# A two-block model with a delta rule, a mixture of experts and two hybrid layers: order of the delta rule's filler work, and the hand-over from the experts to the layers

## The diff under test

In the delta rule, a modulation product is cut in two halves of four k-steps; the halves run after a level's second product, or ahead of the state update for the first two tiles, in the bank of the outputs or of the values. The value and state work of the old tile's second chunk follows the second products of levels 1 and 2 whole. VectorE's output, decay and query work moves behind the level's own work. At the end of the experts, each tile's six rows are read back in two DMAs of three rows, and TensorE starts on the first three; GpSimd drains ahead of the final norm's roots. The first layer's vectors are loaded by the experts' block, the unit matrix is copied by VectorE into a buffer that lives on, and the roots of the first layer's norm for three of four tiles are computed there too, by ScalarE and GpSimd.

```diff
-    def pe(self, bank):
+    def pe(self, bank, half):
 
         n, pe, depth, width = self.product.n, self.nc.tensor, len(self.slots), self.COLS // self.GROUPS
         w, cond = self.slots[n % depth], self.parts[n][1]
-        pe.wait_ge(self.loaded[n % depth].sem, 16 * (n // depth + 1))
-        if n >= 1:
-            pe.wait_ge(self.copied.sem, n)
-        for k in range(KD):
+        if half == 0:
+            pe.wait_ge(self.loaded[n % depth].sem, 16 * (n // depth + 1))
+            if n >= 1:
+                pe.wait_ge(self.copied.sem, n)
+        for k in range(half * KD // 2, (half + 1) * KD // 2):
             for g in range(self.GROUPS):
                 mm = pe.matmul(bank[32 * g:32 * g + 1, 0:width], cond[:, k:k + 1], w[:, k, g * width:(g + 1) * width],
                                start=k == 0, stop=k == KD - 1)
-        mm.then_inc(self.product.sem, self.product.up())
+        if half == 1:
+            mm.then_inc(self.product.sem, self.product.up())
...
-        def later_levels(s):
-            return (1, 2, 3, 4) if s < 2 else (2, 3, 4)
+        BEFORE_STATE = 0
+
+        def later_halves(s):
+
+            if s == 0:
+                return {BEFORE_STATE: (0, 1), 1: (0,), 2: (1,), 3: (0,), 4: (1,), 5: (0, 1)}
+            shared = {2: (0, 1), 3: (0,), 4: (1,), 5: (0, 1)}
+            return {BEFORE_STATE: (0, 1), **shared} if s == 1 else shared
+
+        def later_copies(s):
+            return sum(halves.count(1) for at, halves in later_halves(s).items() if at != BEFORE_STATE)
...
-            if d == 0:
-                pe_.wait_ge(later.copied.sem, later.product.n)
...
-            if d == 0 and l in later_levels(s):
-                later.pe(PS[:, TB, :])
...
+        def later_bank(s):
+            return PS[:, OB if s < NCT else VB, :]
+
+        def later_pe(s, at):
+            for half in later_halves(s).get(at, ()):
+                later.pe(later_bank(s), half)
+
         def value_pe(s, n):
             if vn_mm.n:
                 pe_.wait_ge(vn_ev.sem, vn_mm.n)
+            pe_.wait_ge(later.copied.sem, later.product.n)
...
-                    cfturn_pe()
+                    cfturn_pe((0, 1))
+                    later_pe(s + 1, BEFORE_STATE)
+                    cfturn_pe((2, 3))
                     pe_.wait_ge(cfturn.copied.sem, NT)
                 if old:
                     value_pe(s, 0)
@@ -1043,31 +1060,26 @@
                     pe_.wait_ge(cf_silu.sem, NT)
                     for k in (4, 5):
                         heads_turn_pe(k)
+                if old and new:
+                    later_pe(s + 1, BEFORE_STATE)
                 if old:
                     state_pe(s, 0)
                 if not new:
                     for k in (6, 7):
                         heads_turn_pe(k)
-                if new:
-                    for d in range(2):
-                        first_pe(s + 1, 1, d)
-                if old:
                     value_pe(s, 1)
-                if new:
-                    for d in range(2):
-                        second_pe(s + 1, 1, d)
-                    for d in range(2):
-                        first_pe(s + 1, 2, d)
-                if old:
                     state_pe(s, 1)
                 if new:
-                    for d in range(2):
-                        second_pe(s + 1, 2, d)
-                    for l in range(3, INV):
+                    for l in range(1, INV):
                         for d in range(2):
                             first_pe(s + 1, l, d)
                         for d in range(2):
                             second_pe(s + 1, l, d)
+                        if old and l == 1:
+                            value_pe(s, 1)
+                        if old and l == 2:
+                            state_pe(s, 1)
+                        later_pe(s + 1, l)
                     keys_pe(s + 1)
...
+                if new and BEFORE_STATE in later_halves(s + 1):
+                    later.act(later_bank(s + 1))
                 if s < 0:
                     cf_square_act()
+                    cf_root_act()
                 if not new:
                     for k in range(4, KD):
                         heads_out_act(k)
                 if old:
                     value_act(s, 1)
                 if new:
-                    for _ in later_levels(s + 1)[:-2]:
-                        later.act(PS[:, TB, :])
                     scaled_keys_act(s + 1, kg, egc, kg_r)
-                    later.act(PS[:, TB, :])
+                    later.act(later_bank(s + 1))
                     scaled_keys_act(s + 1, kd[(s + 1) % 2], ekd, kd_r)
-                    later.act(PS[:, TB, :])
+                    for _ in range(later_copies(s + 1) - 1):
+                        later.act(later_bank(s + 1))
                     if s == LAST - 1:
                         cf_silu_act()
                     keys_act(s + 1)
-                    if s < 0:
-                        cf_root_act()
...
                     state_dve(s, 0)
-                    if with_out(s):
-                        out_dve(s, 0)
-                    if s < LAST:
-                        decay_dve(s, 1)
-                    else:
-                        head_sums_dve((1, 2))
+                if not new:
+                    out_dve(s, 0)
+                    head_sums_dve((1, 2))
+                    out_dve(s, 1)
                 if new:
-                    for d in range(2):
-                        first_dve(s + 1, 1, d)
-                    if with_out(s + 1):
-                        query_dve(s + 1)
-                    for d in range(2):
-                        second_dve(s + 1, 1, d)
-                    for d in range(2):
-                        first_dve(s + 1, 2, d)
-                if old:
-                    if s < LAST:
-                        state_dve(s, 1)
-                    if with_out(s):
-                        out_dve(s, 1)
-                if new:
-                    for d in range(2):
-                        second_dve(s + 1, 2, d)
-                    for l in range(3, INV):
+                    for l in range(1, INV):
                         for d in range(2):
                             first_dve(s + 1, l, d)
+                        if old and l == 1 and with_out(s):
+                            out_dve(s, 0)
                         for d in range(2):
                             second_dve(s + 1, l, d)
+                        if old and l == 1:
+                            decay_dve(s, 1)
+                        if old and l == 2:
+                            state_dve(s, 1)
+                        if old and l == 3 and with_out(s):
+                            out_dve(s, 1)
+                        if l == 4 and with_out(s + 1):
+                            query_dve(s + 1)
...
-        y_loaded = [sig(f"y_loaded{t}") for t in range(NT)]
+        Y_CUT = 3
+        y_low, y_high = [sig(f"y_low{t}") for t in range(NT)], [sig(f"y_high{t}") for t in range(NT)]
...
+            for dst, src in first_vectors:
+                sp.dma_start(dst, src).then_inc(vectors_loaded.sem, vectors_loaded.up(16))
             sp.wait_ge(y_all.sem, 1)
             rows = y_rows.rearrange("(t p k) d -> t p k d", p=P, k=8)
             for t in range(NT):
-                sp.dma_start(yk[t], rows[t, :, 0:TOP6, :]).then_inc(y_loaded[t].sem, y_loaded[t].up(16))
+                sp.dma_start(yk[t][:, 0:Y_CUT, :], rows[t, :, 0:Y_CUT, :]).then_inc(y_low[t].sem, y_low[t].up(16))
+                sp.dma_start(yk[t][:, Y_CUT:TOP6, :], rows[t, :, Y_CUT:TOP6, :]).then_inc(y_high[t].sem, y_high[t].up(16))
             sp.dma_start(tile_dst, tile_src).then_inc(tile_loaded.sem, tile_loaded.up(16))
 
         def combine_pe():
             pe_.wait_ge(diags.sem, NT * N_PE)
             for t in range(NT):
-                pe_.wait_ge(y_loaded[t].sem, 16)
-                for half in range(2):
-                    for k in range(N_PE):
-                        mm = pe_.matmul(PS[:, 2 * t + half, :], diag[t][k], yk[t][:, k, half * 512:(half + 1) * 512], start=k == 0, stop=k == N_PE - 1)
-                    mm.then_inc(sum_mm.sem, sum_mm.up())
+                for ks, landed in ((range(Y_CUT), y_low[t]), (range(Y_CUT, N_PE), y_high[t])):
+                    pe_.wait_ge(landed.sem, 16)
+                    for half in range(2):
+                        for k in ks:
+                            mm = pe_.matmul(PS[:, 2 * t + half, :], diag[t][k], yk[t][:, k, half * 512:(half + 1) * 512], start=k == 0, stop=k == N_PE - 1)
+                        if k == N_PE - 1:
+                            mm.then_inc(sum_mm.sem, sum_mm.up())
...
+            dve_.tensor_copy(unit[:, :], ident).then_inc(own_v.sem, own_v.up())
...
-                dve_.wait_ge(y_loaded[t].sem, 16)
+                dve_.wait_ge(y_high[t].sem, 16)
...
+            def next_square(t):
+                act_.wait_ge(final_s.sem, t + 1)
```

(70 more changed lines are left out.)

## What the kernel has to compute

```python
def gated_delta_chunked(q, k, v, g, beta, s0):          # chunks of 64 tokens
    ...
    lmat = jnp.where(tri_strict, jnp.einsum('nbhik,nbhjk->nbhij', kb, kc) * decay, 0.0)
    tinv = lax.linalg.triangular_solve(eye + lmat, jnp.broadcast_to(eye, lmat.shape), left_side=True, lower=True, unit_diagonal=True)
    u = jnp.einsum('nbhij,nbhjv->nbhiv', tinv, vc * bc[..., None])
    w = jnp.einsum('nbhij,nbhjk->nbhik', tinv, kb * jnp.exp(gc)[..., None])
    ...
    def step(s, inp):
        u_i, w_i, a_i, qd_i, kd_i, gl_i = inp
        v_new = u_i - jnp.einsum('bhck,bhkv->bhcv', w_i, s)
        o = jnp.einsum('bhck,bhkv->bhcv', qd_i, s) + jnp.einsum('bhij,bhjv->bhiv', a_i, v_new)
        s = s * gl_i[..., None, None] + jnp.einsum('bhck,bhcv->bhkv', kd_i, v_new)
        return s, o

# first block, end
    x = x + gt2 * moe_ffn(...)        # shared expert + 6 weighted rows for each token
    return rmsnorm(x, g_final)
# second block, start of each layer
    mod = (cond @ mod_w + mod_b)[:, None, :]
    h = rms_norm(x, attn_pre_g) * (1.0 + scale1) + shift1
    proj = h @ w_in
```

## The kernel as it stood

| | before |
|---|---|
| time, median of 3 runs | 2912.46 us (2912.31 to 2913.62) |
| the profiled execution's own time | 2916.26 us |
| its span in the profile | 2914.4 us |
| TensorE busy | 2692.6 us (92%) |
| VectorE busy | 1340.5 us (46%) |
| ScalarE busy | 673.8 us (23%) |
| GpSimd busy | 246.4 us (8%) |
| TensorE clock granted, mean | 0.971 |

### Its profile

One profiled execution on the slowest core, in us unless ns is written; L12 is line 12 of the kernel. 1 busy time (PEld: TensorE's weight loads), 2 busy tenths in 40 slices (PEclk: granted clock), 3 DMA queues, 4 the chain that ended last, 5 costly groups with the idle time before them and its releaser, 6 DMA issues.

```text
span 2914.4 us, 38634 instructions
## 1 busy us (share of the span) xinstructions
PE 2692.6 (92%) x15523; PEld 1737.6 (60%) x15523; DVE 1340.5 (46%) x2777; ACT 673.8 (23%) x1531; POOL 246.4 (8%) x365
## 2 busy tenths in 40 slices
PE   5999888989998989869999999999999999999998
PEld 3545777554433333334466568888854665688887
DVE  2735556452121111254755577744448455533443
ACT  2134332021111111122332433310123314333000
POOL 0000000001111111112110011100012100000000
PEclk9999999999999999979999999999999999999999
DMA  6103543169999999562102036532231111222320
GB/s 239 58 30 124 197 176 139 52 242 352 396 395 406 407 403 392 231 265 75 45 30 87 30 130 222 195 121 89 73 114 36 38 59 34 82 87 87 109 87 29
DMA packets 145945, 463.49 MB, mean 159 GB/s; under 512 B 15294, under 2 KB 28636, under 8 KB 120424
## 3 DMA queue, kind: packets, MB, share of 16 engines
q1 hardware_dynamic: 125604, 409.90, 37.0%
q0 software_dynamic: 18912, 50.36, 4.6%
q10 hardware_dynamic: 1251, 0.77, 0.1%
HBM read 454.61 MB, written 26.28 MB: 165 GB/s over the span
## 4 chain that ended last, share of the span: by engine, by line
PE 47%; DVE 6%; ACT 1%; issue 1%; POOL 0%; DVEq 0%; ACTq 0%; POOLq 0%
PE ps_l L2668 40%; PE ps_l L3190 2%; DVE pT_notsel_l L3167 1%; DVE small_l L3165 1%; PE ps_l L76 1%; PE ps_l L3398 1%; DVE pT_notsel_l L3157 1%; DVE small_l L3516 1%; PE ps_l L3226 0%; PE ps_l L3856 0%; PE ps_l L3272 0%; PE ps_l L159 0%; PE ps_l L2852 0%; PE ps_l L3497 0%; DVE work_l L3530 0%
## 5 line engine op out<-in xcount | busy, mean ns | idle before, releaser
L2158 PE MATMUL ps_m<-w_m,gatheredT_m 128*64 128x512 f32 (+1 forms) x816 | 300.3, 631 | 35.2 <-issue 33.7
L2668 PE MATMUL ps_l<-ring_l,hT_l 128*128 128x256 f32 (+3 forms) x960 | 313.2, 469 | 0.0
L2668 PE MATMUL ps_l<-early,hT_l 128*128 128x512 f32 (+1 forms) x576 | 261.6, 593 | 6.6 <-ACT hT_l L2859 3.0
L2668 PEld LDWEIGHTS ps_l<-ring_l,hT_l 128*128 128x128 f32 x960 | 174.5, 190 | 104.1 <-issue 83.2
L2158 PEld LDWEIGHTS ps_m<-w_m,gatheredT_m 128*64 128x64 f32 (+1 forms) x816 | 106.0, 162 | 166.9 <-issue 164.7
L2668 PE MATMUL ps_l<-hT_l,ring_l 128*128 128x256 f32 (+1 forms) x704 | 179.9, 405 | 0.9 <-ACT arena_l L3747 0.9
L2276 DVE TENSOR_TENSOR silu_m<-silu_m,ps_m 128x256 f32<-128x256 f32 x42 | 17.7, 421 | 338.1 <-ACT silu_m L2228 315.9
L369 PE MATMUL ps_a<-arena_a,ring_a 128*128 128x512 f32 (+2 forms) x496 | 169.0, 517 | 0.9 <-DVE arena_a L516 0.9
L2668 PE MATMUL ps_l<-ring_l,arena_l 128*128 128x256 f32 x768 | 169.1, 379 | 0.7 <-ACT arena_l L168 0.7
L2668 PEld LDWEIGHTS ps_l<-early,hT_l 128*128 128x128 f32 x576 | 105.1, 194 | 106.7 <-issue 96.6
L2668 PEld LDWEIGHTS ps_l<-ring_l,arena_l 128*128 128x128 f32 x768 | 145.8, 190 | 21.4 <-ACT arena_l L168 1.6
(11 more groups left out here) (627 smaller groups left out, 4203.4 us busy)
## 6 DMA issues: line engine op xcount, KB each, us to landing
w_m<-in_exp_w_gate SPq DMA_DIRECT2D x49, 1024.0 KB
w_m<-in_exp_w_up SPq DMA_DIRECT2D x49, 1024.0 KB
w_m<-in_exp_w_down SPq DMA_DIRECT2D x49, 1024.0 KB, 12.5
ring_l<-in_mlp_w SPq DMA_DIRECT2D x22, 2048.0 KB, 7.7
ring_a<-in_mod_w SPq DMA_DIRECT2D x12, 2048.0 KB, 9.5
pT_notsel_l<-in_mod_w POOLq DMA_DIRECT2D x24, 1024.0 KB, 5.7
early<-in_mlp_w SPq DMA_DIRECT2D x10, 2048.0 KB, 8.2
ring_a<-in_w_mod SPq DMA_DIRECT2D x9, 2048.0 KB, 9.2
```

The lines of the kernel that those rows point to most:

```text
L2158: mm = pe_.matmul(PS[h * rows:(h + 1) * rows, 2, :], hg[s % 2][:, k, h * rows:(h + 1) * rows], gu_w[w][:, k, :, :], start=k == 0, stop=k = ...
L2668: mm = pe_.matmul(out, lhsT, rhs, start=start, stop=stop, **group)
```

## On the chip

Change in run time: -1.0%.

| | before | after |
|---|---|---|
| time, median of 4 runs | 2913.04 us (2912.31 to 2913.65) | 2885.2 us (2878.39 to 2891.15) |
| ratio | | 0.9899 (95%: 0.9883 to 0.9914) |
| the profiled execution's own time | 2916.26 us | 2878.39 us |
| its span | 2914.4 us | 2876.4 us |
| clock granted, mean | 0.971 | 0.976 |

The kernel is 27.8 us faster. Its four runs lie 13 us apart, and the profiled one is the fastest. The clock granted was 0.976 and 0.974 in the two faster runs, 0.971 in the two slower. The 14 runs of before beside the first experiments lay 12 us apart too (2907.68 to 2919.66).

What follows compares the result with a forecast made beforehand. Where the change acts, the kernel was taken to be bound by chains through TensorE, not transfers. Terms 16 + 3 + 3 + 3 = 25 us off 2912.5 gave 2888 us, range 2875 to 2900.

Steps and rivals of the forecast that it cites:

- the place, on which the forecast rested: Delta rule: modulation products stand mid-chain while TensorE waits after each level; a product costs 1.93 us, the coverable wait 0.54 us.
- Idle time removed, forecast 16 us: Delta rule: TensorE loses about 16 of 24.9 us of idle ahead of the levels' first products and the modulation products.
- The work itself stays, only moved: Delta rule: the 33.8 us of modulation products stay the same work, only moved to where TensorE's waits are.
- A pause read rightly: Delta rule: one modulation product stood 1.57 us, released by nothing recorded; read as its weight tile still on the way.
- The way to end slower: Delta rule: products bunch at levels 2 to 5; most of 20 waiting 2.5 us for tiles adds 50 us, giving 2937 us.
- Hand-over, forecast 3 + 3 + 3 us: Seam from experts to layers: half-tile read-back 3 us, norm roots and vectors kept across 3 us, early GpSimd drain 3 us.
- the forecast's 16 and 9: 16 us from TensorE idle in the delta rule; 3 + 3 + 3 us from read-back, prologue and drain at the hand-over.

Runs made afterwards that it cites:

- the first experiments: Follow-up runs timed beside the kernel before; listed first are the delta rule's part of the change alone, 2898.81 us, and the hand-over's part alone, 2900.91 us.
- three traces of the old code: Kernel before (2913.04 us), and kernel before with the hand-over's part alone (2900.91 us) or the early drain alone (2906.73 us); delta rule 253.2, 248.5, 247.3 us.
- The other two traces of the old delta code: Kernel before with the hand-over's part of the change alone, 2900.91 us, and kernel before with the early GpSimd drain alone, 2906.73 us.
- the four traces of kernels with halves and spread: Whole change, 2885.2 us; changed kernel with products back in mid-level, 2885.47; kernel before with delta rule's part alone, 2898.81, or products' new schedule alone, 2901.4.

## Afterwards

### Why the prediction was right, and where its sum was not

- **Outcome.** 2888 us was forecast (2875 to 2900) and 2885.2 us measured, 27.8 us less than before where 25 was forecast. The main cause is the new schedule of the modulation products in the delta rule: cut in halves, spread over the tile and put behind a level's second products, they take away TensorE's waits for weight tiles (6.1 us before, none after) and most of those for transposes (14.8 us before, 4.7 with this schedule alone, none with the whole change). With this schedule alone the kernel took 2901.4 us beside 2914.7, and its delta rule 230.5 us in the trace, against 249.7 in the mean of three traces of the old code. The new order of VectorE, values and state took it on to 224.4 (mean of two). The new hand-over gave 12 us more in its stages, and 12 us (8 to 18) when it was run alone.
- **Which part of the schedule does most is not shown.** With the halves, the spread and the new order kept and the products alone put back between a level's two products, the delta rule took 232.0 us in its trace, and the kernel 2885.5 us, where the whole change takes 2885.2. So the place, on which the forecast rested, is worth 6 to 9 us of a stage and nothing that the kernel's times show. Halves and spread alone, with the old place and the old order, were not run.
- **Idle time removed, forecast 16 us: near.** TensorE's idle time in the delta rule fell from 38.8 to 24.1 us, by 14.7. The forecast was read from the waits ahead of the levels' first products and of the modulation products. Over the whole delta rule these fell from 29.6 to 6.4 us; 8.0 us came up instead ahead of the second products.
- **"The work itself stays, only moved": the step that failed.** The same 4818 matmuls took 201.6 us of busy time where they had taken 214.5. The forecast put this at nothing. Of these 12.9 us, 6.2 are in the levels' first products (41.5 to 35.3 us). A level's group of them lasted 1.47 us with the wait for the second direction's transpose inside it, and 1.36 of that counts as busy; without the wait it is 1.15. So waits of some 5 us stood in the busy time (24 such groups). The rest goes with the clock. The granted clock of the stretch rose from 0.94 to 0.98: read microsecond by microsecond, TensorE was at the lower of its two levels (1.2 and 2.4 GHz) for 30.7 us before and for 6.8 after. One such piece of the kernel before, with the keys' products in it, and the same products at the full clock after:

```profile
422.80:431.80 9.00, 8.39 (x120) 8.00 (x118) 3.82 (x6) 2.48 (x9) 0.00 (x0) 0.50 0.27 100
424.71 3.68 PE L974 MATMUL ps_a<-arena_a 64*128 64x64 f32 x32 [0.61 <-DVE arena_a L1175]
...
477.31 2.00 PE L981 MATMUL ps_a<-arena_a 64*128 64x64 f32 x32
```

  Three modulation products fell into such pieces before and took 3.2 to 3.4 us instead of 1.9, which is more than the 3.1 us by which their group's busy time shrank. The other two traces of the old delta code have 23.9 and 20.5 us at the lower level, and the four traces of kernels with halves and spread 3.4 to 10.2. No run changes the clock alone.
  The Trainium skill, "TensorE: Matmul & The Clock Gate", Part 1, says that the throttled clock is the default and that activity releases it. By this rule, the trace agrees: less idle time, and less time at the lower level. Its section "Terms" puts the penalty at the throttled time times the share of pulses held back, which is an estimate of 15 us before and 3.4 after; no run here measures it by itself.
- **A pause read rightly.** A product that stood still for 1.57 us, released by nothing recorded, was taken to be waiting for its weight tile, and it was: the tile landed 0.09 us ahead of it. Six products of the kernel before waited in this way, 6.1 us in all, and none after. The other pauses that the profile marks "issue" grew, from 4.4 us to 11.7 over the delta rule. What they wait for is open, and they take back part of the gain.
- **The way to end slower was a real one.** Products that come too close wait for tiles of 2 MB: put whole behind the second products of the same levels as before, they waited 13.1 us for tiles instead of 6.1, and the kernel gained only 4.7 us in its medians (ratio 0.9987, up to 1.0). The change avoids it by spreading them, with one product ahead of the state update on the first two tiles and the last at level 5. The prediction had the risk, and not what averts it.
- **Hand-over, forecast 3 + 3 + 3 us: 3.6 + 3.4 + 5.0.** The read-back in halves took the stage from 47.6 to 44.0 us, the norm roots and vectors kept across took the prologue from 7.9 to 4.5. TensorE began 6.4 us after the first read-back was issued instead of 10.2, so the half tile did come some 4 us sooner. The mis-sized term is the drain: the barrier fell from 7.1 to 2.1 us, and to 1.3 us with the drain line alone. It was counted at 3 because GpSimd's 8.43 us of waiting had no owner in the rows; most of it was the drain, which took 7.7 us and ended 5.8 us after the last final scale.
- **The stages say 37 us, the times 28.** 25 from the delta rule and 12 from the hand-over are more than the medians show. The traces are single executions: that of the kernel before was 3.2 us slower than its median and that of the changed kernel, its fastest, 6.8 us faster, and with these 10 us the 37.9 between the two executions become 27.8. In medians the delta rule's part alone gave 14.5 us (9 to 20) and the hand-over's alone 12.4, together 26.9. That is near the forecast's 16 and 9. Why the stage of the delta rule shows 25 us where its kernel's times show 14.5 is open, as only one execution of each kernel leaves a trace. The granted clock goes with it: 0.976 and 0.974 in the fastest runs of the changed kernel and of its delta part alone, 0.971 and 0.970 in the slowest.

### What to carry to other kernels

Filler work on TensorE belongs where TensorE waits. Set between two dependent products when the second is ready to go, it lengthens the chain by nearly its full length: with a product of 1.93 us between them the second products began 3.25 us after the first ones, and without one 1.30 us (levels 3 and 5 of one tile of the kernel before). A filler that reads streamed weights must also be paced by its loads. A pause with no releaser named can be such a wait: add the time from issue to landing to the load's issue, and compare with the start of the product, before making the levels shorter. And a block that ends in a barrier should have its slow drain issued as soon as its last DMA is out, while the other engines still have work.

### What the runs showed of the hardware that was not expected

- GpSimd's drain at the end of the block, which has indirect DMAs, held every engine. It took 7.7 us; with one more drain issued after the last indirect DMA (8.5 us, beside other work) the one at the end took 0.7, and the barrier fell from 7.1 to 1.3 us.
- A wait for a DMA can stand in the profile as a pause without a releaser: products of the kernel before that began 0.09 us after their tile's landing are marked "issue" or with another engine's name.
- TensorE pauses in the midst of a row of like products, without a wait that the profile shows. In the changed kernel's timeline:

```profile
292.88 0.50 PE L956 MATMUL ps_a<-arena_a 64*64 64x64 f32 x9
...
294.81 0.91 PE L956 MATMUL ps_a<-arena_a 64*64 64x64 f32 x23 [1.43 <-issue]
```

  Over the delta rule these pauses sum to 11.7 us, and to 4.4 before the change, waits for tiles left out. A transfer of the instruction queue stands near those that were looked at (one packet of 0.02 MB between 299.0 and 301.7 us, where the keys' products pause for 2.26 us). But such a packet comes every 6 us or so there, so that it stands near shows little. That TensorE waits for its instructions there is a guess; it wasn't tried.
- The same kernel's times lie 12 us apart (0.4%) with nothing to tell the runs apart but a granted clock between 0.969 and 0.973. A change of a few us can only be read from its stage in the traces.
